# A two-layer hybrid recurrent trunk: the RWKV gate's input mixed on GpSimd instead of VectorE, and work of ScalarE and VectorE put in another order around the key and value projections

**Trace summary.** The page is one execution under the profiler, slowest core; times in us unless marked ns, Lnnn a source line. Parts: engine busy times, 40 slices in busy tenths (PEclk is TensorE's granted clock), DMA queues, the critical chain, the costliest instruction groups (busy, mean ns, idle before and its releaser), DMA issues.

```text
span 1920.8 us, 42961 instructions
## 1 busy us (share of the span) xinstructions
PE 1756.6 (91%) x18617; PEld 1662.7 (87%) x18617; DVE 1015.3 (53%) x1471; ACT 766.7 (40%) x1025; POOL 144.6 (8%) x181
## 2 busy tenths in 40 slices
PE   7999878899999999997999867778899999999997
PEld 6999876799999999996888766665599999999997
DVE  4476775644433444456878656643744442444444
ACT  4353354355522223323566245532445531222243
POOL 1042550000000000110000000012010000000000
PEclk8999999899999999998999768887899999999999
DMA  4321141333332223421222200010144332223321
GB/s 129 88 67 52 51 117 34 89 121 87 90 97 66 87 87 93 110 77 34 67 67 78 57 3 4 4 36 14 27 100 122 87 97 79 76 87 100 87 67 58
DMA packets 234685, 139.03 MB, mean 72 GB/s; under 512 B 4720, under 2 KB 229360, under 8 KB 234544
## 3 DMA queue, kind: packets, MB, share of 16 engines
q1 hardware_dynamic: 226784, 116.73, 21.0%
q0 software_dynamic: 4880, 15.99, 3.3%
q10 hardware_dynamic: 2880, 4.21, 0.6%
HBM read 128.74 MB, written 8.16 MB: 71 GB/s over the span
## 4 chain that ended last, share of the span: by engine, by line
PE 81%; DVE 8%; ACT 5%; issue 3%; POOL 1%; DMA 1%; ACTq 0%; DVEq 0%; SPq 0%; POOLq 0%
PE ps L340 64%; PE ps L2425 1%; PE ps L1870 1%; PE ps L2419 1%; PE ps L1617 1%; ACT w_head L304 1%; PE ps L1082 1%; PE ps L1851 1%; PE ps L2434 1%; DVE w_rest L309 1%; PE ps L1158 1%; PE ps L1889 1%; PE ps L2701 1%; ACT mix L2524 0%; DVE odd_quad L2628 0%
## 5 line engine op out<-in xcount | busy, mean ns | idle before, releaser
L340 PE MATMUL ps<-x_split,w_head 128*128 128x272 f32 (+1 forms) x5312 | 897.8, 291 | 23.0 <-DVE x_split L1407 7.6
L340 PEld LDWEIGHTS ps<-x_split,w_head 128*128 128x128 f32 x5312 | 761.4, 191 | 37.7 <-issue 26.8
L340 PE MATMUL ps<-x_split,w_rest 128*128 128x272 f32 (+1 forms) x2656 | 554.5, 290 | 0.0
L304 ACT ACTIVATE w_head<-w_raw 128x1024 fp32r<-128x1024 f32 (+1 forms) x205 | 227.2, 1108 | 583.4 <-PE ps L340 566.8
L340 PEld LDWEIGHTS ps<-x_split,w_rest 128*128 128x128 f32 x2656 | 420.3, 191 | 0.0
L309 DVE TENSOR_TENSOR w_rest<-w_raw,w_head 128x1024 fp32r<-128x1024 f32 (+1 forms) x205 | 267.1, 1303 | 175.9 <-ACT w_head L304 175.9
L340 PE MATMUL ps<-hidden_split,w_head 128*128 128x272 f32 x1408 | 233.2, 287 | 0.0
L340 PEld LDWEIGHTS ps<-hidden_split,w_head 128*128 128x128 f32 x1408 | 198.0, 188 | 0.0
L340 PE MATMUL ps<-hidden_split,w_rest 128*128 128x272 f32 x704 | 145.3, 287 | 0.0
L1448 DVE TENSOR_TENSOR hT<-hT,ps 128x544 f32<-128x544 f32 (+1 forms) x40 | 28.8, 721 | 161.6 <-PE ps L340 161.6
L340 PEld LDWEIGHTS ps<-hidden_split,w_rest 128*128 128x128 f32 x704 | 110.1, 188 | 0.0
(11 more groups left out here) (453 smaller groups left out, 2107.7 us busy)
## 6 DMA issues: line engine op xcount, KB each, us to landing
w_raw<-in_w_ffn_gate SPq DMA_DIRECT2D x44, 512.0 KB, 3.8
w_raw<-in_w_ffn_up SPq DMA_DIRECT2D x44, 512.0 KB, 3.8
w_raw<-in_w_ffn_down SPq DMA_DIRECT2D x32, 704.0 KB, 4.6
w_raw<-in_w_in_even SPq DMA_DIRECT2D x29, 512.0 KB, 3.8
w_raw<-in_w_ple_gate SPq DMA_DIRECT2D x16, 512.0 KB, 4.0
w_raw<-in_w_out_even SPq DMA_DIRECT2D x8, 512.0 KB, 4.1
w_raw<-in_rw_wr SPq DMA_DIRECT2D x8, 512.0 KB, 4.0
w_raw<-in_rw_wk SPq DMA_DIRECT2D x8, 512.0 KB, 4.0
```

The costliest lines, as they stand in the source:

```text
L304: act.activation(wh[:, s, 0:kt * P], raw[:, s, 0:kt * P], ACT.Copy).then_inc(head_ok[s], 1)
L340: mm = pe.matmul(ps[:, 2 * s + h, 0:half.stop - half.start], w[:, s, k * P:(k + 1) * P], x[:, k, half], start=first and k == 0, stop=k == ...
```

**Starting point.**

| | before |
|---|---|
| median of three executions | 1925.4 us (1923.37 to 1926.74) |
| profiled execution, its own time | 1923.37 us |
| span of that profile | 1920.8 us |
| mean granted TensorE clock | 0.942 |
| TensorE matmul busy | 1756.6 us (91%) |
| VectorE busy | 1015.3 us (53%) |
| ScalarE busy | 766.7 us (40%) |
| GpSimd busy | 144.6 us (8%) |
| share of TensorE in the chain that ended last | 81% (VectorE 8%, ScalarE 5%) |

**Task.**

```python
def rwkv7_mixer(xn, s_wkv, x_last, v_first, mu, w_r, w_k, w_v, w_o, w0, w1, w2,
                a0, a1, a2, vmix, g1, g2, k_k, k_a, r_k, ln_w, ln_b):
    x_prev = jnp.concatenate([x_last[:, None, :].astype(xn.dtype), xn[:, :-1]], axis=1)
    xmix = xn[:, :, None, :] + (x_prev - xn)[:, :, None, :] * mu
    xr, xw, xk, xv, xa, xg = [xmix[:, :, m] for m in range(6)]
    r = xr @ w_r
    k = xk @ w_k
    v = xv @ w_v
    log_w = -jnp.exp(-jax.nn.softplus(-(w0 + jnp.tanh(xw @ w1) @ w2).astype(f32)) - 0.5)
    a = jax.nn.sigmoid((a0 + (xa @ a1) @ a2).astype(f32))
    g = jax.nn.sigmoid(xg @ g1) @ g2
    kk = (k * k_k).astype(f32).reshape(bsz, t_len, H_C, N_C)
    kk = kk * lax.rsqrt(jnp.maximum(jnp.sum(kk * kk, axis=-1, keepdims=True), 1e-24))
    k = k.astype(f32) * (1.0 + (a - 1.0) * k_a)
    ...
```

**Modification.** The gate's inputs are made on GpSimd, in two instructions for a tile (multiply by a column, add) and in two slots instead of three; they start when the split of the key's input is done. The gate products stand one, two, two and three behind key units 1 to 4, instead of two behind each. On ScalarE the key factor of tile 6 is made after the first four tiles of the value's input, and behind value units 0 to 2 the late key work (`act_late_keys`) stands ahead of the head of the next weights. On VectorE `normed` stands after the rest of the weights and the copy of the value unit, instead of ahead of them.

```diff
@@ act_k
-            key_factor(act, KT - 2)
             act_x(act, "rw_v", range(4))
             act.wait_ge(mm_ok[0], used["rw_k"][0] + 4)
             ahead(act_head, act, "rw_k", 0, 3, True)
+            key_factor(act, KT - 2)
             key_squares(act, KT - 2, 0)
@@ act_v
             for i, s, t, last in units_of("rw_v"):
+                if t < 3:
+                    act_late_keys(act, KT - 3 + t)
                 act.wait_ge(mm_ok[s], used["rw_v"][s] + i + 1)
                 ahead(act_head, act, "rw_v", s, i, last)
-                if t < 3:
-                    act_late_keys(act, KT - 3 + t)
                 if t == 2:
...
-        g1_after = {1: (0, 1), 2: (2, 3), 3: (4, 5), 4: (6, 7)}
-        gate_mixed = {0: (0, 1, 2), 1: (3, 4), 2: (5, 6), 3: (7,)}
+        g1_after = {1: (0,), 2: (1, 2), 3: (3, 4), 4: (5, 6, 7)}
@@ gate_products
-        gate_slots = two(ymix[:, 1, :]), raw[:, :, D:D + TH], two(resetO)
+        gate_slots = two(ymix[:, 1, :]), raw[:, :, D:D + TH]
...
-            pe.wait_ge(*O1.dve.at(f"gy{j}"))
+            pe.wait_ge(*O1.pool.at(f"gy{j}"))
             for h in range(2):
-                mm = pe.matmul(ps[:, 6 + h, 0:TH], low2[j // 3][:, j % 3 * P:(j % 3 + 1) * P], gate_slots[j % 3][:, h, :],
+                mm = pe.matmul(ps[:, 6 + h, 0:TH], low2[j // 3][:, j % 3 * P:(j % 3 + 1) * P], gate_slots[j % 2][:, h, :],
                                start=j == 0, stop=j == KT - 1)
             mm.then_inc(*O1.pe.done(f"g1{j}"))
 
-        def gate_input(dve, j):
-
-            if j >= 3:
-                dve.wait_ge(*O1.pe.at(f"g1{j - 3}"))
-            dve.scalar_tensor_tensor(out=gate_slots[j % 3], in0=two(dx[:, j, :]), scalar=col("rw_mu", 8 * mixes["rw_g1"] + j),
-                                     in1=two(xn[:, j, :]), op0=ALU.mult, op1=ALU.add).then_inc(*O1.dve.done(f"gy{j}"))
+        def mixed_on_pool(pool, slot, mu, k, done):
+            pool.tensor_scalar(slot, two(dx[:, k, :]), col("rw_mu", 8 * mu + k), None, ALU.mult).then_inc(
+                *O1.pool.done(f"{done}m"))
+            pool.wait_ge(*O1.pool.at(f"{done}m"))
+            pool.tensor_tensor(slot, slot, two(xn[:, k, :]), ALU.add).then_inc(*O1.pool.done(done))
@@ pool_k
+            pool.wait_ge(*O1.dve.at(f"rw_kl{KT - 1}"))
+            for j in range(KT):
+                if j >= 2:
+                    pool.wait_ge(*O1.pe.at(f"g1{j - 2}"))
+                mixed_on_pool(pool, gate_slots[j % 2], mixes["rw_g1"], j, f"gy{j}")
@@ dve_k
                 if t < KT - 3:
                     key_tile(dve, t)
-                for j in gate_mixed.get(t, ()):
-                    gate_input(dve, j)
@@ dve_v
                 if t == 3:
                     norm_sums(dve)
-                for j in spread_after.get(t - 1, ()):
-                    normed(dve, j)
                 dve.wait_ge(mm_ok[s], used["rw_v"][s] + i + 1)
                 ahead(dve_rest, dve, "rw_v", s, i, last)
...
                 dve.tensor_copy(v_sample[:, t, :], ps[:, 2 * s + 1, TP // 2:T - TP // 2]).then_inc(bank_free[s], 1)
+                for j in spread_after.get(t - 1, ()):
+                    normed(dve, j)
```

**Forecast.** The prediction took TensorE to bound this stretch, idling only where a neighbour is late. Its terms 5.6 + 9.4 - 3.8 gave +11.2 us, with slower matmuls perhaps adding about 1 us: 1937 us, range 1932 to 1942.

**After the run.** The edit cost 1.3% of the run time.

The changed kernel takes 1951.85 us (median of four executions, 1945.75 to 1953.1) against 1926.07 us before (four executions, 1923.37 to 1927.89). The ratio is 1.0129, with a 95% interval of 1.0104 to 1.0154: slower by 25.8 us, and above the 1932 to 1942 us of the forecast.

A forecast was written before the change was run, and what follows sets the result against it.

The forecast's parts named there:

- That term: Value units 5 to 7: normed behind head, rest and copy makes TensorE's spreads wait and the end later, 9.4 us together.
- Two waits of TensorE, behind units 5 and 6: Fourth spread starts about 4.5 us after unit 5 instead of 1.0: 3.5 us of wait, the same after unit 6.
- The units behind the waits: Some slower matmuls behind the new waits may add about 1 us, on top of the +11.2 us sum.
- The end, behind unit 7: Behind value unit 7, four more VectorE operations of 0.6 us end the stretch 2.4 us later.
- The late heads: Value units 0 to 3: heads behind late key work delay units 2, 3 and 4 by 2.2, 4.4 and 5.6 us.
- The third wait forecast: Value unit 4 starts 5.6 us later, after 4.4 us for unit 3, through the late heads.
- The gate's inputs on GpSimd: Key units: earlier input gains about 5.0 us; product 7's wait for its slot and two GpSimd instructions gives about 1.9 back.
- The first wait: First gate product's wait of about 3.4 us for an input behind a VectorE key tile goes; with faster matmuls, 5.0 us gained.
- The later key factor: On ScalarE, a later key factor lets the value's input start sooner: 0.7 us gained.

**Why the prediction had the way right and the size wrong.**

**The main cause.** The kernel takes 25.8 us more, and most of it comes from one edit: VectorE's normed now runs behind the rest and the copy of the next value unit, while TensorE's fourth, sixth and eighth spread need a PSUM bank that normed frees. Moved alone in the kernel before, it took the time from 1925.4 to 1945.9 us; put back alone in the changed kernel, it left 1928.3 us. The prediction named the mechanism and gave it 9.4 us; in the traces the part from the first spread to the first matmul behind the stretch of the key and value projections took 48.8 instead of 30.8 us, so it costs 18.0 us. That term was mis-sized, and it is the step that failed:

- Two waits of TensorE, behind units 5 and 6. Forecast 3.5 us each, measured 3.4 each. But the spread pair took 6.5 us in all (1068.38 to 1074.88) instead of 1.9, so 4.6 us each, because the spread behind the wait ran slower: 2.07 us against 1.06 when the clock stayed up.
- The units behind the waits. The prediction gave them "about 1 us" for the whole kernel. Unit 6 took 8.83 and unit 7 8.08 us instead of 6.18 and 6.20: 4.5 us. The clock granted in unit 6 was 0.67, a mean over a part at the lower level (1.2 GHz), where six matmuls took 1.36 us, and a part at the full one (2.4 GHz), where they took 0.75. Putting 26 matmuls of the whole array in each gap brought it to 1.00 and both units to 6.2 us. The kernel before had shown this effect in its key unit 2, 6.79 us behind a wait of 3.4 us; the prediction used it for the wait that was removed and did not apply it to the waits that were made.
- The end, behind unit 7. Forecast 2.4 us for four more operations of VectorE, measured 4.3 us (10.7 against 6.4 us). The last spread waits 3.4 us as well, and 16 matmuls (3.27 us) stand between it and VectorE's last two operations; in the kernel before these matmuls were done before VectorE came to those operations. The prediction followed VectorE alone there.

Together 4.6 + 2.6 + 4.6 + 1.9 + 4.3 = 18.0 us. The whole stretch became 23.9 us longer where 11.2 were forecast; 8.6 of the 12.7 us between them are this term, 3.6 the gate's inputs below.

The Trainium skill ("TensorE: Matmul & The Clock Gate", Part 1) says that the array's default state is the throttled one and that activity releases it. The profiles agree in part: the clock was 0.67 in the unit behind the gap and 1.00 with the gap filled by matmuls of the whole array, but with the gap filled by matmuls of 16 rows, TensorE busy for all of 6.52 us, it was 0.67 again.

**The late heads: right in mechanism and size, the last part of it by luck.** Standing ahead of the head of the next weights, the late key work delays head, rest, bank copy and next key tile. Forecast 5.6 us; the part of the trace took 32.1 instead of 26.3 us, and 26.3 again with that edit put back. TensorE's waits for the key tile were 2.08 and 2.07 us, against 2.2 us each forecast. The third wait forecast, 1.2 us ahead of value unit 4, did not show. In its place units 3 and 4 ran 1.5 us slower (13.72 instead of 12.17 us, at a granted clock of 0.88). With normed put back they ran at full speed, and the wait was there, 0.92 us.

**The gate's inputs on GpSimd: wrong by about 3.6 us.** The prediction was a net gain of 3.1 us (5.0 gained, 1.9 back). The first wait did go, as said. But the two GpSimd instructions for a tile took 3.0 to 5.1 us, not 2.4, so that product 4 waited 0.5 us and product 7 2.9 us, together the 3.4 us of the wait that was removed, and the unit behind the latter ran at a lower clock: 7.39 instead of 6.01 us. The stretch from key unit 0 to the last pair took 52.8 against 52.3 us before, and 52.3 with the gate's inputs put back on VectorE. It took 51.3 and 54.1 us with GpSimd in two kernels whose edits lie behind it, so the loss of 0.5 us is within what varies by itself, but the gain of 3.1 us did not come in any of them. The estimate of 1.2 us for each instruction came from a tensor_tensor of 128x512 and was used for a tensor_scalar with a column operand as well, which took 1.64 to 2.71 us.

**The later key factor: right.** Forecast 0.7 us gained, measured 0.5 (21.0 against 21.5 us). It was not put back alone, but the other three edits were, and the 21.0 us stayed each time.

**What stays open.** The part of the kernel behind the stretch, with the same instructions, took 840.5 us against 834.3. The difference lies mostly in one place, at a lower granted clock for the same 694 matmuls (before, then changed; columns: us; busy PE, PEld, DVE, ACT, POOL; granted clock; DMA share, GB/s):

```profile
1295.76:1385.61 89.85, 73.25 (x694) 45.33 (x695) 52.07 (x79) 32.73 (x44) 12.66 (x13) 0.78 0.06 14
```

```profile
1318.78:1413.62 94.84, 77.78 (x694) 47.29 (x693) 52.01 (x79) 32.92 (x44) 12.66 (x13) 0.73 0.06 13
```

These lines are from one execution each. Over the eight kernels profiled, this rest took 834.3 to 840.5 us, and it follows no single edit: 834.3 us with the late key work put back, 836.4 with the gate's inputs put back, 837.8 with normed put back, 836.5 in the kernel before with normed moved alone, 840.0 and 840.5 with the waits filled. For that reason the single edits, timed by the whole kernel, do not add up, and the sizes above are taken from the stretch itself. The kernel before, unchanged, took from 1919.5 to 1932.7 us in 13 executions, so a difference of 6 us between single executions need not come from an edit. Whether the rest is tied to the change or to chance was not settled.

What a wait costs beyond itself is open as well. The wait of 2.9 us ahead of product 7 was followed by a key unit of 7.39 us in the changed kernel and by one at a granted clock of 1.00 with normed put back, though the edit lies behind both; and of the two waits of 2.1 us in the value units, only the second was followed by slower matmuls.

**What to carry to other kernels.**

When an operation frees a buffer that the bounding engine needs next, look at what the new place puts ahead of it: here a chain of head, rest and copy that starts only when that same engine has finished its unit, so that the wait is paid in full each time. Before pricing a wait of TensorE, look in the trace for a wait of that length that is there already, and for how the matmuls behind it ran: here 3.4 us of wait cost 7.2 us behind unit 5 and 6.5 us behind unit 6, with the slower matmuls behind it. A removed wait need not be a gain: here GpSimd, which removed it, had to wait for its two slots to come free and took up to 5.1 us for a tile, and the 3.4 us came back as waits of 0.5 and 2.9 us.

**What the runs showed of the hardware that was not expected.**

Being busy did not keep TensorE's clock up. With three matmuls of 16x512 put into the gap where TensorE waits behind value unit 5, the engine was busy for all of 6.52 us and was granted 0.67, in the gap and in the unit behind it; with 26 matmuls of 128 rows and 272 columns in the same gap it was granted 1.00 in both. The first were float32, the second float32r, so the rows are not the only difference.

GpSimd and VectorE slowed each other when both worked in SBUF. In the changed kernel the same operation of a key tile (L2246, 128x544) took about 0.71 us seven times and 1.85 us once, beside a GpSimd instruction. With the gate's inputs on VectorE, in the kernel before and with them put back, the same operation took 0.71 to 0.72 us all eight times. VectorE and GpSimd at that time (start, us, instruction):

```profile
983.04 0.71 DVE L2244 TENSOR_TENSOR mix<-mix 128x544 f32<-128x544 f32 x1
983.67 1.85 DVE L2246 TENSOR_TENSOR mix<-mix 128x544 f32<-128x544 f32 x1
985.45 0.71 DVE L2247 TENSOR_TENSOR mix<-mix 128x544 f32<-128x544 f32 x1
```

```profile
983.48 1.47 POOL L2175 TENSOR_TENSOR mix<-mix 128x544 f32<-128x544 f32 x1
984.92 2.67 POOL L2172 TENSOR_SCALAR w_raw<-mix,vectors 128x544 f32<-128x544 f32 x1
```

VectorE's L2246 starts just behind the GpSimd tensor_tensor and ends 0.6 us after it. On the other side, GpSimd's tensor_scalar took 1.64 us at its shortest and 2.71 us at its longest; during the longest, from 976.09 us on, VectorE's operations kept 0.62 to 0.71 us. The Trainium skill ("SBUF — State Buffer", SBUF: two separate sides) says that the two engines share a pair of ports that one of them holds for a whole instruction while the other waits. The rows agree with that in kind: in the lines above VectorE is the one that waits, during the longest tensor_scalar GpSimd is the slow one. VectorE stands nowhere in the chain of work that ended last through the changed kernel's key units, so its own slowing cost no time there; how much of GpSimd's waits came from its slowing was not measured.
